# A two-layer trunk: own places for the first modulation blocks, the convolution's average inside the attention, and eight late blocks in the latent attention

## The diff under test

The eight front blocks get four places of their own (`front_raw`), outside the ring, and are all multiplied ahead of the convolution's first product; the ring holds units alone until the early blocks. The broadcasts of gains and gate biases and the two layer-0 caches, and the latent cache, are issued by SP after the first five units in place of GpSimd. The first average (`average(0)`) and the squares after it move into steps 21 and 22 of the first attention, the second average right behind its last step, and ScalarE makes three taps in every step. Of the 16 late blocks 8 go to steps 6, 8, ... 20 of `attend(1)` and 8 to steps 1, 3, ... 15 of `attend(2)`; the places of the context and latent keys and the loading order follow.

```
+LATE_1 = 8
+LATE_STEPS = {1: (6, 2), 2: (1, 2)}
-LAST_SPLITS = {12: 0, 18: 1}
+LAST_SPLITS = {15:0,19:1}
+LN_AT = 21
...
-        order = ([("block", d) for d in range(FRONT - 2)] + [("unit", 0)] +
-                 [("block", d) for d in range(FRONT - 2, FRONT)] + [("unit", u) for u in range(1, base["out", 0])] +
+        order = ([("unit", u) for u in range(base["out", 0])] +
                  [("block", d) for d in range(FRONT, FRONT + EARLY)] +
                  [("unit", u) for u in range(base["out", 0], base["lat", 1])] +
-                 [("block", d) for d in range(FRONT + EARLY, FRONT + EARLY + LATE)] +
-                 [("unit", u) for u in range(base["lat", 1], n_units)])
+                 [("block", d) for d in range(FRONT + EARLY, FRONT + EARLY + LATE_1)] +
+                 [("unit", u) for u in range(base["lat", 1], base["out", 1])] +
+                 [("block", d) for d in range(FRONT + EARLY + LATE_1, FRONT + EARLY + LATE)] +
+                 [("unit", u) for u in range(base["out", 1], n_units)])
...
-            if a == 1 and LATE_FROM <= s < LATE_FROM + LATE:
-                return LATE_0 + s - LATE_FROM
+            if a > 0:
+                k, between = divmod(s - LATE_STEPS[a][0], LATE_STEPS[a][1])
+                if between == 0 and 0 <= k < (LATE_1 if a == 1 else LATE - LATE_1):
+                    return LATE_0 + k + (0 if a == 1 else LATE_1)
...
-                    if order[n] == ("unit", base["out", 1] + 1):
+                    if order[n] == key_places[0]:
                         sp.wait_ge(psT_free, first["attend2"]["T"])
...
+            load_block(3)
+            for d in range(FRONT_PLACES, FRONT):
+                sp.wait_ge(aside_used, d - FRONT_PLACES + 1)
+                load_block(d)
+                if d == 5:
+                    load_in_order(0, 1)
+            load_in_order(1, SMALL_LOADS)
+            sp.wait_ge(psT_full, 2)
+            sp.wait_ge(spread_full, FRONT)
+            (gains, caches and gate biases, issued by SP)
+            load_in_order(SMALL_LOADS, len(order))
...
-                        for _ in range(3 if s < 9 else 2):
+                        for _ in range(3):
                             tap()
...
+                    if a == 0 and i == LN_AT:
+                        average(0)
...
-            average(0)
+            average(1)
+            o_transpose(0, NT - 1)
             pe.wait_ge(spread_free, LATE_0)
+            pe.wait_ge(hT_lo, H["att0"] + NT - 1)
+            out_part(0, 0, (0, 1))
             pe.wait_ge(hT_lo, H["att0"] + NT)
-            out_part(0, 0, (0, 1))
-            average(1)
             out_part(0, 0, (2,))
...
-            pe.wait_ge(spread_free, LATE_0 + LATE)
+            pe.wait_ge(spread_free, LATE_0 + LATE_1)
```

`average(0)` now waits for the convolution's adds on GpSimd and VectorE itself:

```
+                if n == 0:
+                    pe.wait_ge(conv_chain, CW)
+                    pe.wait_ge(conv_chain_p, adds_before(len(p_taps)))
+                else:
+                    pe.wait_ge(ln_in, 1)
```

More of the change, by code:

```diff
@@ L46 @@
 RING = 3
+SMALL_LOADS = 5
 S = 3
@@ L53 @@
 FRONT, EARLY, LATE = ADA // 3, ADA, 2 * ADA // 3
+FRONT_PLACES = 4
 PREP_ASIDES = 2
-LATE_FROM = 6
+LATE_1 = 8
+LATE_STEPS = {1: (6, 2), 2: (1, 2)}
 LAT_SPLIT = 23
-LAST_SPLITS = {12: 0, 18: 1}
+LAST_SPLITS = {15:0,19:1}
 DIFF_AT = (4, 7, 10)
@@ L188, in trunk_step @@
         raw_tail = sb("raw_tail", [P, 2048])
-        stage_c, stage, stage_w, arow = phase(("stage_c", [2 * KD, P], F32), ("stage", [P, P], F32),
-                                              ("stage_w", [P, P], F32), ("arow", [P, FRONT, YN], F32))
+        stage_c, stage, stage_w, arow, front_raw = phase(
+            ("stage_c", [2 * KD, P], F32), ("stage", [P, P], F32), ("stage_w", [P, P], F32),
+            ("arow", [P, FRONT, YN], F32), ("front_raw", [P, FRONT_PLACES, SLOT], F32))
         zq, cpad, yc, qT0, kT0, PT0, ck0, cv0 = phase(
@@ L297, in trunk_step @@
         moe_w = [A[f"l1_moe_{w}"].rearrange("e (k p) n -> e p k n", p=P) for w in ("w1", "w3", "w2")]
-        order = ([("block", d) for d in range(FRONT - 2)] + [("unit", 0)] +
-                 [("block", d) for d in range(FRONT - 2, FRONT)] + [("unit", u) for u in range(1, base["out", 0])] +
+        order = ([("unit", u) for u in range(base["out", 0])] +
                  [("block", d) for d in range(FRONT, FRONT + EARLY)] +
                  [("unit", u) for u in range(base["out", 0], base["lat", 1])] +
-                 [("block", d) for d in range(FRONT + EARLY, FRONT + EARLY + LATE)] +
-                 [("unit", u) for u in range(base["lat", 1], n_units)])
+                 [("block", d) for d in range(FRONT + EARLY, FRONT + EARLY + LATE_1)] +
+                 [("unit", u) for u in range(base["lat", 1], base["out", 1])] +
+                 [("block", d) for d in range(FRONT + EARLY + LATE_1, FRONT + EARLY + LATE)] +
+                 [("unit", u) for u in range(base["out", 1], n_units)])
+        key_places = [order[n] for n, entry in enumerate(order) if n > 3 and order[n - 2] == ("unit", base["out", 1] - 1)
+                      or n > 3 and order[n - 3] == ("unit", base["out", 1] - 1)]
         place = {entry: n % RING for n, entry in enumerate(order)}
@@ L347, in trunk_step @@
                 takes("prep0", t=4)
-                takes("attend0", a=24, b=3, t=24 + NT)
-                takes("lnorm", t=2)
+                takes("attend0", a=24, b=3, t=24 + NT + 2)
             else:
@@ L374, in trunk_step @@
         mods_ready = sem("mods_ready")
-        gate_bias_in = sem("gate_bias_in")
+        gate_bias_in = [sem(f"gate_bias_in{l}") for l in range(2)]
         c_in, c_turned = sem("c_in"), sem("c_turned")
         aside_landed = [sem(f"aside_landed{i}") for i in range(RING)]
+        front_landed = [sem(f"front_landed{i}") for i in range(FRONT_PLACES)]
         aside_used = sem("aside_used")
@@ L387, in trunk_step @@
         cache_in = sem("cache_in")
+        diff_cache_in = sem("diff_cache_in")
         x_in = sem("x_in")
@@ L522, in tgroup @@
                 turned += sum(at <= s for at in DIFF_AT)
+            if a == 0:
+                turned += LN_AT <= s
             return first[f"attend{a}"]["T"] + s + turned
@@ L536, in otgroup, with lngroup @@
             f = first[f"attend{a}"]["T"] + (NT if a == 2 else 0)
-            return f + otile_at(t) + t if t < NT - 1 else f + 8 * NT + NT - 1
+            return f + otile_at(t) + t if t < NT - 1 else f + 8 * NT + NT - 1 + 2 * (a == 0)
+        def lngroup(n):
+            return first["attend0"]["T"] + (8 * NT + NT if n else LN_AT + NT - 1)
         def ckvT(h):
@@ L690, in latent_tile @@
             i = m - NT
-            at = place["unit", base["out", 1] + 1 + i // 2] * SLOT + i % 2 * MLA_H * QK
+            at = place[key_places[i // 2]] * SLOT + i % 2 * MLA_H * QK
             return raw[:, at:at + MLA_H * QK]
@@ L754, in aside_at, with spread_due @@
                 return EARLY_0 + PREP_ASIDES + s
-            if a == 1 and LATE_FROM <= s < LATE_FROM + LATE:
-                return LATE_0 + s - LATE_FROM
-            return None
+            if a > 0:
+                k, between = divmod(s - LATE_STEPS[a][0], LATE_STEPS[a][1])
+                if between == 0 and 0 <= k < (LATE_1 if a == 1 else LATE - LATE_1):
+                    return LATE_0 + k + (0 if a == 1 else LATE_1)
+            return None
+        def spread_due(a, s):
+            return aside_at(a, s - 1) if s > 0 or a == 0 else None
         def aside_raw(d):
+            if d < FRONT:
+                return front_raw[:, d % FRONT_PLACES, :].rearrange("p (k n) -> p k n", k=KD)
             at = place["block", d] * SLOT
@@ L763, in trunk_step, with block_landed @@
         psX, psY = psB[2], psA[2]
+        def block_landed(d):
+            if d < FRONT:
+                return front_landed[d % FRONT_PLACES], 16 * (d // FRONT_PLACES + 1)
+            return aside_landed[(d - FRONT) % RING], 16 * ((d - FRONT) // RING + 1)
         def aside_rows(d):
@@ L822, in load_block @@
                 l, u = blocks[d]
-                sp.dma_start(aside_raw(d), ada_w[l][:, :, u * YN:(u + 1) * YN]).then_inc(aside_landed[d % RING], 16)
+                sp.dma_start(aside_raw(d), ada_w[l][:, :, u * YN:(u + 1) * YN]).then_inc(block_landed(d)[0], 16)
             def load_in_order(a, b):
@@ L841, in _ @@
             sp.dma_start(cst[:, :], A["consts"]).then_inc(c_in, 16)
-            load_in_order(0, RING)
+            for d in range(3):
+                load_block(d)
             for (l, w), r in V_N.items():
@@ L869, in _ @@
             sp.dma_start(x[:, 1:NT, :], A["x_sample"][0].rearrange("(t p) n -> p t n", p=P)).then_inc(x_in, 16)
-            load_in_order(RING, len(order))
+            load_block(3)
+            for d in range(FRONT_PLACES, FRONT):
+                sp.wait_ge(aside_used, d - FRONT_PLACES + 1)
+                load_block(d)
+                if d == 5:
[3 more added lines that the diff above has]
+            sp.wait_ge(spread_full, FRONT)
```

(94 more changed lines are left out.)

## The computation

```
m = silu(cond) @ ada_w + ada_b                 # per layer: shift, scale, gate for two sub-layers
sh1, sc1, g1, sh2, sc2, g2 = split(m, 6)
h = rms_norm(x, n1_g) * (1 + sc1) + sh1
# layer 0: convolution module || grouped-query attention; then dense SwiGLU
#   conv: a * sigmoid(b), 31 taps per channel, layer_norm over 512 channels, silu
# layer 1: differential attention || multi-head latent attention; then top-2-of-8 experts
x = x + g1 * (concat(left, right) @ w_out)
h = rms_norm(x, n2_g) * (1 + sc2) + sh2
x = x + g2 * ffn(h)
```

## The kernel as it stood

| what | value |
|---|---|
| time, median of 3 runs | 1394.53 us (1392.4 to 1396.1) |
| the profiled execution, its time and its span | 1396.96 us, 1395.1 us |
| PE, DVE, ACT, POOL busy | 1278.0, 888.0, 760.2, 292.8 us |
| DMA, mean over the span | 199 GB/s |
| 660 to 680 us (`attend(1)` with blocks): PE busy, granted clock, DMA | 20.00 of 20 us, 1.00, 337 GB/s |
| 760 to 780 us (`attend(2)`): PE busy, granted clock, DMA | 17.40 of 20 us, 0.64, 54 GB/s |

### One profiled run, no edit

The page is one execution under the profiler, slowest core; times in us unless marked ns, Lnnn a source line. Parts: engine busy times, 40 slices in busy tenths (PEclk is TensorE's granted clock), DMA queues, the critical chain, the costliest instruction groups (busy, mean ns, idle before and its releaser), DMA issues.

```text
span 1395.1 us, 19755 instructions
## 1 busy us (share of the span) xinstructions
PE 1278.0 (92%) x7731; PEld 1123.2 (81%) x7731; DVE 888.0 (64%) x1131; ACT 760.2 (54%) x1113; POOL 292.8 (21%) x248
## 2 busy tenths in 40 slices
PE   5896998899999998998968889999999999999895
PEld 3794566799889986995656788989889989889793
DVE  1448756553434344765585425888889789799685
ACT  3467674442323234433364224777777777777673
POOL 0367860200010012000042020030312312303103
PEclk9997799999999998998977695999999999999998
DMA  9852893243443345314912030899899899899882
GB/s 308 235 147 83 281 327 129 91 151 101 135 142 121 114 141 168 121 61 139 303 38 87 5 116 16 277 329 333 270 338 335 268 348 315 282 337 327 277 281 83
DMA packets 178361, 277.68 MB, mean 199 GB/s; under 512 B 7120, under 2 KB 105192, under 8 KB 178264
## 3 DMA queue, kind: packets, MB, share of 16 engines
q1 hardware_dynamic: 176040, 269.87, 58.3%
q0 software_dynamic: 2224, 6.49, 1.7%
HBM read 274.02 MB, written 2.31 MB: 198 GB/s over the span
## 4 chain that ended last, share of the span: by engine, by line
PE 75%; DVE 9%; issue 7%; ACT 4%; DMA 2%; POOL 2%; SPq 1%; DVEq 0%; ACTq 0%; POOLq 0%
PE psB L2015 5%; PE psB L2017 5%; PE psB L2016 5%; PE psB L1512 4%; PE psB L1514 4%; PE psB L1513 4%; PE psA L2015 4%; PE psA L2017 4%; PE psA L2016 3%; PE psB L1598 3%; PE psB L1653 2%; PE psB L1748 2%; PE psB L1747 2%; PE psB L1749 2%; PE psA L1966 2%
## 5 line engine op out<-in xcount | busy, mean ns | idle before, releaser
L2638 DVE TENSOR_TENSOR Wl<-raw,Wh 128x1408 fp32r<-128x1408 f32 (+2 forms) x144 | 247.2, 1740 | 57.9 <-ACT Wh L1412 57.2
L2078 DVE TENSOR_TENSOR Wl<-raw,Wh 128x2048 fp32r<-128x2048 f32 (+4 forms) x64 | 133.8, 2096 | 138.3 <-ACT Wh L1052 137.9
L1412 ACT CAST Wh<-raw 128x1408 fp32r<-128x1408 f32 (+2 forms) x144 | 196.9, 1374 | 27.5 <-PE psA L2017 14.4
L1052 ACT CAST Wh<-raw 128x2048 fp32r<-128x2048 f32 (+4 forms) x64 | 110.1, 1725 | 109.0 <-PE psB L1749 64.2
L2015 PE MATMUL psA<-Wh,hTh 128*128 128x352 f32 x360 | 118.4, 329 | 0.7 <-ACT hTl L1418 0.7
L2017 PE MATMUL psA<-Wh,hTl 128*128 128x352 f32 x360 | 116.5, 324 | 0.0
L2016 PE MATMUL psA<-Wl,hTh 128*128 128x352 f32 x360 | 116.0, 322 | 0.0
L948 POOL TENSOR_TENSOR yc<-yc,work 128x414 f32<-128x414 f32 x90 | 100.8, 1142 | 54.3 <-ACT work L1151 51.8
L1512 PE MATMUL psB<-Wh,hTh 128*128 128x256 f32 (+2 forms) x356 | 104.9, 295 | 5.1 <-DVE Wl L2078 2.3
L1513 PE MATMUL psB<-Wl,hTh 128*128 128x256 f32 (+2 forms) x356 | 104.0, 292 | 0.0
L1514 PE MATMUL psB<-Wh,hTl 128*128 128x256 f32 (+2 forms) x356 | 104.0, 292 | 0.0
(11 more groups left out here) (378 smaller groups left out, 3392.5 us busy)
## 6 DMA issues: line engine op xcount, KB each, us to landing
raw<-in_l_moe_w SPq DMA_DIRECT2D x108, 704.0 KB, 5.7
raw<-in_l_ada_w SPq DMA_DIRECT2D x48, 1024.0 KB, 6.2
raw<-in_l_ffn_w SPq DMA_DIRECT2D x28, 1024.0 KB, 5.3
raw<-in_l_moe_w SPq DMA_DIRECT2D x27, 768.0 KB, 6.3
gate_b<-in_l_moe_w SPq DMA_DIRECT2D x18, 768.0 KB, 7.0
gate_b<-in_l_moe_w SPq DMA_DIRECT2D x18, 704.0 KB, 5.8
raw_tail<-in_l_moe_w SPq DMA_DIRECT2D x18, 704.0 KB, 5.6
raw<-in_l_w_in SPq DMA_DIRECT2D x11, 1024.0 KB, 5.7
```

Source lines behind the costliest of these rows:

```text
L1052: act.copy(hi_of(u), raw_of(u)).then_inc(hi_ready, 1)
L1412: act.copy(half_of(Wh, h), raw_half(h)).then_inc(half_hi, 1)
L2078: dve.tensor_tensor(lo_of(u), raw_of(u), hi_of(u).bitcast(F32), ALU.subtract).then_inc(lo_ready, 1)
L2638: dve.tensor_tensor(half_of(Wl, h), raw_half(h), half_of(Wh, h).bitcast(F32), ALU.subtract).then_inc(half_lo, 1)
```

## Expected

The prediction took the kernel as one long chain on TensorE, 92% of the span busy, with time won at its waits. Terms of 6 + 5 + 3 = 14 us took 1394.5 to 1380.5 us, 8 times in 10 between 1370 and 1391.

## On the chip

The kernel now needs 0.69% less time.

The changed kernel takes 1384.98 us (median of 7 runs, 1382.78 to 1387.63) against 1394.53 us before, a ratio of 0.9931 with a 95% interval of 0.9916 to 0.9946: 9.6 us less. The two profiled executions differ by more, 13.9 us of span. The same stage of the same code differs between executions, too: up to the end of the first output projection three kernels with the same code there took 129.1 to 134.3 us.

What follows compares the result with a forecast made beforehand.

Steps and rivals of the forecast that it cites:

- three terms: Three places before the experts: front 6 us, average 5 us, late blocks 3 us less, in sum 14 us.
- The averages of the convolution's layer norm: Around the first attention's end and the output product: 12.7 us of waits and averages become about 7; counted 5 us.
- The front: Before and in the convolution's first product: earlier last block and tile, transfer engines no longer shared with first weights; 6 us.
- block 7 follows block 6 directly, so the last tile comes some 5 us earlier: Front: block 7 runs ahead of the convolution's product, so its spread and the last normalised tile come some 5 us earlier.
- the broadcasts and caches: Front: they no longer share the transfer engines with the first input weights; part of the 6 us.
- The late blocks: Eight leave the second attention, about 12 us less, and enter the latent attention, 9 us more, a third hidden in waits.
- The strongest way to the other side: Average waits for GpSimd's last add; moved blocks at half clock grow latent attention over 25 us; about 1402 us; slower 0.07.

## Afterwards

### Why the prediction came out near, with two of its three terms wrong

Forecast were 1380.5 us within 1370 to 1391, faster, by 14 us. Measured were 1385.0 us, 9.6 us less. The direction and the range held; the way there did not. Of the three terms, 6, 5 and 3 us, only the 5 us came; that the sum still came near is luck, as a line of the change that had no term brought the rest.

**The main cause.** The gain is that of two parts of the change: the convolution's averages, moved into and behind the first attention, and one line that moves the splitting of the output projection's first two weight units from steps 12 and 18 of the latent attention to steps 15 and 19. The kernel before with these two alone took 1384.66 us, 0.9929 of before, and the whole change took 0.9931. The averages alone gave 0.9969, the line alone 0.9953. The changed kernel with the front put back took 1384.68 us (0.9928), and with the late blocks put back 1384.39 us (0.9916): neither part shows a gain, where the intervals of these ratios reach 2 to 3.5 us to either side.

**The averages of the convolution's layer norm, forecast at 5 us: right.** TensorE's waits of 3.56 and 1.61 us behind the attention went but for 0.24 us, the first average runs inside the attention at the full clock in 3.05 us where it took 4.48 behind the waits, and did not wait for GpSimd. Alone the new averages gave 4.3 us (1.7 to 4.5 thousandths, 2.4 to 6.3 us), and over ten profiled executions the stretch from the first attention's start to the end of the output projection was 5.1 us shorter with them on average. The attention itself grew from 83.2 to 88.0 us, 1.7 us more than the average's 3.05. ScalarE, which makes three of the convolution's taps in each step, waits there for GpSimd 12.3 us in all where it waited 6.6 us; that this made the 1.7 us is not shown, as executions with the old averages took 82.2 to 86.9 us for this attention.

**The front, forecast at 6 us: wrong, no gain that the times show.** The step "block 7 follows block 6 directly, so the last tile comes some 5 us earlier" held: the input projection began 4.5 us earlier. (The wait of 1.90 us stood ahead of the last quarter of the convolution's product, not of its whole other half.) The step that failed is that the broadcasts and caches, once out of the way of the first input weights, would cost nothing later. They were put on the issuer of the weights: SP spent from 52.8 to 65.8 us issuing 21 small transfers (most 0.43 us each, the four gate biases 4.8 us) before it issued the sixth unit's load. That load took up to 10.8 us to land, and TensorE waited 4.11 us for its weights. With the small transfers issued two units later this load was issued 10.1 us earlier and landed within 5.5 us, the wait went, the first attention started 5.3 us earlier, and the kernel took 1381.5 us. The Trainium skill, DMA: Bandwidth & Descriptors, section "Issuing engines are not separate DMA queues", says that the sequencer's time to initiate a transfer is usually small relative to the transfer. One small transfer agrees, 0.43 us of issuing for 4.8 to 8.7 us until it landed; it was 21 in a row that held back the load behind them.

**The late blocks, forecast at 12 us less and 9 us more, net 3: the mechanism right, both sizes too large, no net gain that the times show.** The comparison is with the kernel that has the averages and the split line but not the moved blocks. The differential attention fell from 66.0 to 57.1 us, 8.9 us and not 12: the forecast took TensorE to have no wait there, and with every second block gone it waits for ScalarE, 7.6 us in all where it was 4.2. The latent attention grew from 50.2 to 57.3 us, 7.1 us and not 9, at a granted clock of 0.93 where it was 0.80. The medians of these two kernels are equal (1384.66 and 1384.98). The comparison of before and after alone, 54.5 to 57.3 us, hides this, as the split line had shortened the latent attention at the same time.

**The line that was not priced.** The prediction gave no term to `LAST_SPLITS`, the steps in which the output projection's first two weight units are split; the line moves work of the same length by three steps and by one. Alone it was worth 6.5 us by its ratio (4.0 to 9.2 us), the averages 4.3 us, so it is likely the larger part, though the intervals overlap. In the kernel before, ScalarE's 1.89 us cast of weights fell right ahead of its cast of an output tile, VectorE waited 2.04 us for that tile, and in the step after VectorE's own 2.28 us for the same weights came ahead of the row reduction that the exponential needs. The exponentials came late in two steps running, TensorE waited 1.33 and 1.27 us, and then five scores took 1.59 us each in place of 0.81 to 0.86: 1.2 GHz, half of the full clock. With the line changed the latent attention took 49.4 to 51.0 us in the three runs without moved blocks, and 54.0 and 54.5 us without it. That the placing of the splits is what shortens the attention is shown. That the waits brought the clock down is read from the order of events in the traces, and what sets the length of the slow stretch stays open: a wait of 1.34 us went before six such scores in the kernel with the new averages and the old steps, one of 1.06 us before two in two of the kernels with the new steps, and before none in the third. The line is also needed by the moved blocks: with them and the splits back in steps 12 and 18, ScalarE waited 8.77 us for weights that were now loaded behind the blocks.

**The strongest way to the other side**, a latent attention that grows by over 25 us at the half clock with waits for transfers, did not come. More work raised the clock: eight blocks' matmuls added to the kernel before, with no other effect, took the granted clock there from 0.75 to 0.91 and the attention from 54.5 to 55.9 us. The Trainium skill, TensorE: Matmul & The Clock Gate, section "HAM oscillation — how this bites in real kernels", tells of a kernel in which the wait for a transfer after each short group of matmuls brings the engine back to its low clock again and again. The trace of the kernel before agrees in that waits went ahead of the low clock; they were waits of 1.33 and 1.27 us for ScalarE, and one stretch of five scores at 1.59 us followed.

### What to carry to other kernels

Give every line of a change its own term, the ones that only shift work by a few steps too: where ScalarE and VectorE alternate with TensorE, moving two weight splits by three steps and by one made an attention of 54 us 4 to 5 us shorter. Undo each part by itself before crediting it: two traces showed 6 us for the moved blocks and 2.7 us for the front, and the times showed neither. A transfer taken out of the way of another is still issued by someone, so look at what waits behind it on its new issuer.

### What the runs showed of the hardware

In the latent attention TensorE's work was almost free in one run: 128 more matmuls, about 8 us at the full clock by the 1.07 us of a block, added 1.4 us, as the granted clock rose from 0.75 to 0.91. The whole kernel did not get faster by it (1.0019, 0.9995 to 1.0043). A small transfer cost SP 0.43 us of issuing in the changed kernel, a broadcast to 128 partitions and a plain load of a cache alike, so 17 of them with four larger ones held the queue of one issuer for 13 us. And single executions of one kernel differ by up to 12.6 us (1390.3 to 1402.9 with the added matmuls), so one profile of a kind is not a comparison.
